# First stage of a hybrid decoder step: other places for transposes, squares and the copies of the norm weight's row

### What is the reference?

```python
def rms_norm(x, g):
    xf = x.astype(jnp.float32)
    y = xf * lax.rsqrt(jnp.mean(xf * xf, axis=-1, keepdims=True) + NORM_EPS)
    return (y * g.astype(jnp.float32)).astype(x.dtype)

def decoder_layer(x, ...):                 # x (B, T, 1024)
    h = rms_norm(x, ln1)
    rq, rk, rv, rg, aq, ak, av, gr, ga = jnp.split(h @ w_in_l, split_idx, axis=-1)
    # retention over rq, rk, rv, rg; dilated window attention in three groups over aq, ak, av;
    # both projected, gated, summed, projected, added to x
    # RMSNorm -> squared-ReLU MLP -> add; gated per-layer embedding -> add
# then a last RMSNorm; outputs y, retention states, window K/V buffers
```

### Which lines change?

Two dictionaries now say before which projection a tile is transposed (`TURN_AT`) and squared (`SQUARE_AT`). Transposes, before two tiles ahead of the group 0 projections only, are now placed also between projections of group 1 and of queries and keys; the first projection follows its own tile's transpose. The small matmuls and copies of `tables` come before the second projection and not behind it, with the square of tile 2 behind the copies on ScalarE. The two copies of the norm weight's row from PSUM to `gt1` go from ScalarE to VectorE.

```diff
--- before.py
+++ after.py
@@ -443,6 +443,12 @@
         if t % 4 == 3:
             FIRST += [("v", 1, t - 3 + i) for i in range(4)] + ([qk_item(t - 3 + i) for i in range(4)] if t < 8 else [])
     FIRST += [("smV", 0), ("smV", 1)]
+    TURN_AT = {("v", 0, 1): (1,), ("v", 0, 2): (2, 3), ("v", 1, 2): (4,), ("v", 1, 3): (5,), qk_item(1): (6,), qk_item(2): (7,),
+               ("v", 0, 6): (8,), ("v", 0, 7): (9,), ("v", 1, 5): (10,), ("v", 1, 7): (11,), qk_item(5): (12,), qk_item(7): (13,),
+               ("v", 0, 10): (14,), ("v", 0, 11): (15,), ("v", 1, 9): (16,)}
+    SQUARE_AT = {("v", 0, 0): (1,), ("v", 0, 2): (3,), ("v", 1, 0): (4,), ("v", 1, 1): (5,), ("v", 1, 2): (6,), qk_item(0): (7,),
+                 ("v", 0, 4): (8,), ("v", 0, 5): (9,), ("v", 1, 4): (10,), ("v", 1, 5): (11,), qk_item(4): (12,), qk_item(5): (13,),
+                 ("v", 0, 8): (14,), ("v", 0, 9): (15,), ("v", 1, 8): (16,)}
 
     def rows_out(it):
         if it[0] == "v":
@@ -899,15 +905,12 @@
         pe.wait_ge(*at("cf"))
         pe.wait_ge(*at("cb"))
         turn_x(0)
-        turn_x(1)
         for it in FIRST:
-            if it[0] == "v" and it[1] == 0:
-                t = it[2]
-                if t + 2 < 17:
-                    turn_x(t + 2)
-            pe_project(it)
+            for t in TURN_AT.get(it, ()):
+                turn_x(t)
             if it == ("v", 0, 1):
                 tables()
+            pe_project(it)
         pe_scores(0)
         pe_scores(1)
         for s in range(NIT):
@@ -1228,25 +1231,17 @@
 
         A.dma_start(out=grow, in_=ln1g[0:1, 0:512]).then_inc(*c_gt("gr", by=16))
         A.dma_start(out=grow2, in_=ln1g[0:1, 512:1024]).then_inc(*c_gt("gr", by=16))
-        for i in range(2):
-            act.wait_ge(*at("gtp", i))
-            A.copy(out=gt1[:, 512 * i:512 * (i + 1)], in_=bank(bank_of["gt", i])).then_inc(*act_ev("gt", i))
         square(0)
-        square(1)
-        square(2)
         turned(0)
-        square(3)
-        turned(1)
         for it in FIRST:
-            if it[0] == "v" and it[1] == 0:
-                t = it[2]
-                if t + 2 < 17:
-                    turned(t + 2)
-                if t + 4 < 17:
-                    square(t + 4)
-            act_project(it)
+            for t in SQUARE_AT.get(it, ()):
+                square(t)
+            for t in TURN_AT.get(it, ()):
+                turned(t)
             if it == ("v", 0, 1):
                 tables()
+                square(2)
+            act_project(it)
         act_probs(0)
         act_probs(1)
         for s in range(NIT):
@@ -1590,6 +1585,9 @@
             V.scalar_tensor_tensor(out=hb[t % 2][0:rows, :], in0=xt[t % NX][0:rows, :], scalar=st0[t % 4][0:rows, 2:3],
                                    in1=gt1[0:rows, :], op0=ALU.mult, op1=ALU.mult).then_inc(*dve_h("h", t))
 
+        for i in range(2):
+            dve.wait_ge(*at("gtp", i))
+            V.tensor_copy(out=gt1[:, 512 * i:512 * (i + 1)], in_=bank(bank_of["gt", i])).then_inc(*dve_h("gt", i))
         for t in range(17):
             scaled(t)
         for it in FIRST:
```

### What did one profiled run look like?

How to read it: one execution, slowest core, us unless ns; L and a number is a source line. 1 busy time by engine, 2 the same in 40 slices (tenths; PEclk the granted TensorE clock), 3 DMA queues, 4 the chain that set the end, 5 groups by cost and what they waited for, 6 DMA issues and landing times.

```text
span 1468.2 us, 26697 instructions; the slowest of 8 cores (1457.3 to 1468.2 us)
## 1 busy us (share of the span) xinstructions
PE 1386.1 (94%) x8972; PEld 749.2 (51%) x9083; DVE 831.3 (57%) x1602; ACT 596.6 (41%) x1317; POOL 282.4 (19%) x343
## 2 busy tenths in 40 slices
PE   5999989999699989999999999999999999999996
PEld 2445656666454444445555555555455455444443
DVE  2224447777846565554443356455755756747786
ACT  4555436666346556673222235422022021021665
POOL 2111215444404345442000011100000000000111
PEclk9999999999799999999999999999999999999999
DMA  9553253341642224107311062949999999991122
GB/s 216 139 89 108 93 114 88 65 91 39 128 105 88 69 68 80 38 21 161 84 30 29 1 176 83 150 72 165 168 175 147 178 150 174 150 150 47 65 81 87
DMA packets 51532, 152.72 MB, mean 104 GB/s; under 512 B 5692, under 2 KB 27161, under 8 KB 46280
## 3 DMA queue, kind: packets, MB, share of 16 engines
q0 software_dynamic: 8352, 43.52, 20.2%
q10 hardware_dynamic: 1540, 44.00, 15.9%
q1 hardware_dynamic: 41508, 63.49, 14.7%
HBM read 173.67 MB, written 64.81 MB: 162 GB/s over the span
## 4 chain that ended last, share of the span: by engine, by line
PE 86%; DVE 5%; issue 3%; ACT 2%; DMA 2%; POOL 1%; SPq 0%; another core or an unknown queue 0%; DVEq 0%; ACTq 0%; POOLq 0%
PE psum L286 76%; DMA xu<-x 2%; PE psum L710 1%; PE psum L653 1%; PE psum L679 1%; POOL sm L1970 1%; DVE sm L1845 1%; PE psum L293 1%; PE psum L784 1%; PE psum L1094 0%; PE psum L1033 0%; DVE xb L1771 0%; PE psum L692 0%; PE psum L744 0%; PE psum L826 0%
## 5 line engine op out<-in xcount | busy, mean ns | idle before, releaser
L286 PE MATMUL psum<-h2T,wm 128*128 128x411 bf16 (+1 forms) x1280 | 226.0, 339 | 5.3 <-DMA wm<-w_up 4.2
L286 PE MATMUL psum<-wm,rT 128*128 128x512 bf16 x996 | 221.5, 379 | 1.7 <-DVE xb L1762 0.2
L1342 ACT ACTIVATE rl<-psum 128x411 f32<-128x411 f32 (+1 forms) x160 | 82.0, 513 | 315.8 <-PE psum L286 315.7
L1771 DVE TENSOR_TENSOR xb<-psum,xb 128x512 f32<-128x512 f32 x256 | 174.9, 690 | 36.4 <-DVE xb L1771 29.7
L286 PE MATMUL psum<-wr,hT 128*128 128x512 bf16 x738 | 174.0, 381 | 4.5 <-issue 1.8
L286 PEld LDWEIGHTS psum<-h2T,wm 128*128 128x128 bf16 x1280 | 124.5, 98 | 105.1 <-issue 8.7
L1780 DVE TENSOR_TENSOR rT<-psum,rl 128x411 bf16<-128x411 f32 (+1 forms) x160 | 93.7, 586 | 131.7 <-ACT rl L1342 131.7
L286 PEld LDWEIGHTS psum<-wm,rT 128*128 128x128 bf16 x1024 | 99.5, 98 | 117.3 <-issue 1.1
L286 PE MATMUL psum<-hT,wqk 128*128 128x512 bf16 x610 | 146.7, 381 | 3.1 <-ACT q1T L1154 1.6
L286 PE MATMUL psum<-hT,t1w 128*128 128x411 bf16 (+1 forms) x640 | 118.3, 337 | 1.7 <-ACT sg L1393 1.7
L286 PEld LDWEIGHTS psum<-wr,hT 128*128 128x128 bf16 x768 | 71.2, 98 | 78.6 <-issue 4.5
(11 more groups left out here) (237 smaller groups left out, 1967.3 us busy)
## 6 DMA issues: line engine op xcount, KB each, us to landing
ks<-ck ACTq DMA_DIRECT2D x16, 1023.5 KB, 37.9
vs<-cv ACTq DMA_DIRECT2D x16, 1023.5 KB, 29.8
wm<-w_up POOLq DMA_DIRECT2D x8, 1024.0 KB, 48.6
wm<-w_dn POOLq DMA_DIRECT2D x8, 1024.0 KB, 42.0
y<-xb SPq DMA_DIRECT2D x16, 512.0 KB, 2.6
kt<-rk SPq DMA_DIRECT2D x17, 432.0 KB, 3.7
xb<-x SPq DMA_DIRECT2D x14, 512.0 KB, 10.1
wr<-w_ret POOLq DMA_DIRECT2D x6, 1024.0 KB, 11.9
```

The costliest lines, as they stand in the source:

```text
L286: ins = T.matmul(out, lhsT=l, rhs=r, start=(i == 0), stop=(i == n - 1))
L1342: A.activation(out=rl[nu % 4][:, 0:w], in_=ps[:, nu % 4, 0:w], func=AF.Relu).then_inc(*act_up("rl", j, fi, bi))
L1771: V.tensor_tensor(out=xv, in0=ps[0:rows, bank_of["dn", j, t, hf], :], in1=xv, op=ALU.add).then_inc(*dve_dn("dadd", j, t, hf))
```

### What were the times without the change?

| what | us |
|---|---|
| median of three executions (1464.77 to 1466.35) | 1466.29 |
| the profiled execution, slowest core (cores 1457.3 to 1468.2) | 1468.2 |
| TensorE busy in it | 1386.1 (94%) |
| VectorE, ScalarE, GpSimd busy | 831.3, 596.6, 282.4 |
| `FIRST` ends and the first scores begin on TensorE | 112.76 |
| x tiles 0 to 15: ScalarE's square of one tile, VectorE's scaling of one | 1.06, 1.28 |
| a projection of eight 128x512 matmuls at 55.22 us | 1.89 |
| busy share of the 16 DMA engines, 13 to 47 us | 1.01 |
| the same, 47 to 55 us | 0.13 |
| issue to landing of a wqk piece (256 KB), median | 14.8 |

### What was predicted before the run?

The prediction took TensorE to bound the kernel, except in its first 36 us, where it waits for tiles. Gains of 5 and 2.5 us, less about 1, made 6.5: 1466.3 - 6.5 = 1459.8 us, range 1455.5 to 1464.3.

### Faster or slower?

The edit cost 0.65% of the run time.

The changed kernel takes 1474.83 us (1473.04 to 1476.47, four executions), against 1466.32 us before on the same chip: a ratio of 1.0065, with a 95% interval of 1.0053 to 1.0077. By the two medians it is 8.5 us slower. The forecast was 1459.8 us, so the sign was wrong. In some executions of every kernel in the later session one die ran at a lower granted clock, and they took longer (1701.83 us, for one, at 0.82 to 0.84); all medians and ratios here leave them out.

What follows compares the result with a forecast made beforehand.

Steps and rivals of the forecast that it cites:

- the sign: Whole kernel: faster, 1459.8 us against 1466.3; chance of faster by over 0.2% 0.82, within 0.2% 0.13, slower 0.05.
- spreading squares and transposes removes most of: Later part of the first stage: most of the transposes' 2.8 us of waits for hb goes, a gain of 2.5 us.
- placed tiles 2 and 3: First stage's start: tile 2's transpose near 26.5 us, tile 3's near 30, third projection near 31 instead of 35.3.
- The early lead: First stage's start: projection 0 and the tables fill waits for tiles 1 and 2; group 1 some 5 us earlier.
- The wait for weights: Query and key projections: their weights' loads are issued behind tile 3, a wait costing about 1 us.
- the full attention stage: Stage behind the first: 79.28 of 80 us busy, its work unchanged, so the lead should reach the end.
- The copies of the norm row: First stage's start: ScalarE no longer copies the norm row (1.07 us), so tile 0 comes about 2 us earlier.
- The way to a slower kernel: First stage: tiles 2 and 3 come serially, query and key weights land late, 1469 us; slower by over 0.2%: 0.05.

### Why was the prediction wrong?

**The main cause.** The change squares tiles 8 to 16 only one or two projections before their transpose. From the start of the square over root and scaling to the start of the transpose the chain needs 3.8 us (4.1 at tile 10), one projection takes 1.73, and the transpose stands ahead of the next projection in TensorE's program, so TensorE stands idle at it. TensorE's waits for the scaled tile behind 48 us rose from 2.8 to 10.8 us on every core. With nothing changed but the squares, those of tiles 8 to 16 two projections earlier and those of tiles 4 to 7 one or two, there were none, and the kernel was faster than the one before: 0.9969 of its time (0.9952 to 0.9987) instead of 1.0065. With the start of the kernel before and only the later places of squares and transposes changed, the loss was all there: first scores at 122.3 us, against 121.9 with the whole change and 114.2 before it.

**The step that failed.** The prediction put "spreading squares and transposes removes most of" the 2.8 us of late waits, a gain of 2.5 us. It took for granted that a spread square comes early enough. The waits grew by 8.0 us, and TensorE's clock fell behind some of them. The stretch from the first query matmul to the first scores grew from 64.9 us to between 73.1 and 76.3, by 8.2 to 11.4 us. The needed sum could be made from the trace before, here core 0, tile 8:

```profile
56.41 1.07 ACT L1211 ACTIVATE jk<-xt 128x1024 bf16<-128x1024 f32 x1
60.22 0.61 PE L890 MATMUL psum<-identb,hb 128*128 128x128 bf16 x8 [0.93 <-DVE hb L1590]
```

Square start to transpose start was 3.8 us, with two projections between them and a wait of 0.93. One projection less is 1.73 us more of waiting, some 2.7 us, and the two dictionaries show one projection at tiles 10, 12 and 16. The changed kernel waited 2.99, 2.64 and 2.61 us there. The prediction placed tiles 2 and 3 by such durations, and not tiles 8 to 16.

**The sizes close.** Three cores of the changed kernel (4, 5 and 7) show no low clock in this stretch and need 73.1 us: 64.9 plus the 8.0 us of added waits is 72.9. Three cores have one low stretch of TensorE's clock and need 74.8, two have two and need 76.2 to 76.3. So each low stretch, at 1.2 GHz instead of 2.4, cost 1.6 to 1.7 us; behind one wait of 2.99 us the next 16 matmuls took 5.30 us and not 3.62. By medians, 8.0 us of added waits and 1.7 for one low stretch, less the 2.0 us by which the queries began earlier, come to the 7.7 us of lag at the first scores. The kernel with the squares two earlier has neither waits nor low stretches there, and all its cores need 61.2 us. Over all runs the clock fell in this stretch only at waits of 2.6 to 3.0 us: 7 times in the changed kernel and 15 times in the one with only the later places changed, of 24 such waits each. Where no wait was over 0.94 us it never fell. The Trainium skill, "TensorE: Matmul & The Clock Gate", section "What's actually happening", says that the clock of the array follows how busy TensorE has been; by that rule the added waits bring the low stretches, and the trace agrees for five cores of eight, while the other three had the same waits and kept 2.4 GHz.

**The early lead, mis-sized.** The prediction had 5 us from the new start (first projection right behind its own tile's transpose, tables ahead of the second, norm row copied by VectorE); the queries began 2.0 us earlier (47.2 against 49.3, medians). Even that is near the scatter: the four kernels with the new start began them at 47.2 to 48.3 us, and of the two with the old start one began them at 49.3 and the other, with the same program up to there, at 48.2. The new start alone, with the later places of the kernel before, left the whole time at 1.0006 (0.999 to 1.0023). The first projection did begin 9.6 us earlier, but what followed was slower than the durations used. On core 6 tile 2's transpose, placed at 26.5 us, came at 29.05, tile 3's, placed at 30, at 32.94, and the third projection, placed at 31, at 33.74. The chain of waits of the changed kernel, core 6 (start, duration, what), says where that went:

```profile
6.00 10.31 DMA wv<-w_v
...
19.17 1.36 PE psum L882 x2
20.53 0.51 PE psum L885 x2
21.05 1.36 PE psum L882 x2
22.41 0.52 PE psum L885 x2
22.93 1.36 PE psum L882 x2
24.29 0.52 PE psum L885 x2
24.81 0.20 PE psum L889
25.00 3.58 PE psum L286 x16
...
29.14 1.16 ACT jk L1214 x2
```

The first projection waited for the second half of its weights, which landed at 16.3 us. The small matmuls of the tables stood on the chain for 5.8 us; the first pair of them took 1.43 us here, and 0.80 on every core of the kernel before. The second projection took 3.57 us (3.3 to 3.6 over the cores) where it took 1.9 to 2.3. Then tile 3 was squared only behind that projection's copy, at 29.14, and TensorE waited 2.88 us for it: the same fault as at the later tiles. On this core the matmuls from 19 to 29 us ran at about half of their later rate, while the granted clock of the trace reads 1.00 there; on four of the eight cores the second and third pair of the tables ran at the full rate. What halves the rate there stays open, and no run tried to change it. Nor did a run separate the order of the tables from the copies on VectorE, whose own share stays open.

**The wait for weights.** The prediction took off about 1 us for a wait for the query and key weights. TensorE has no such wait in the trace of the changed kernel.

**What held.** The lag of the first stage was carried through nearly unchanged, as the full attention stage had suggested: 7.7 us at the scores, 8.1 at the retention projections, the gates and the MLP. The copies of the norm row did leave ScalarE, and tile 0 was transposed at 11.3 us instead of 13.3 (medians), the 2 us that were forecast. The way to a slower kernel that the prediction named was the right kind, a serial chain of square, root, scaling and transpose with TensorE idle, but its cost was looked for at tiles 2 and 3 and not at tiles 8 to 16, and at 1469 us it was too small.

**The transposes' new places do no harm.** With early squares they need 61.2 us from queries to scores, where the kernel before needs 64.9. Of the 3.7 us, 2.8 are its three late waits, which early squares at the old places might have removed as well; no run tried that, so what the new places gain by themselves is not shown.

### What carries over to other kernels?

When work for a later tile is spread between units of a busy engine, count for each tile the latency of its whole chain over the engines against the units that lie between its first step and its use. Here up to 4.14 us against 1.73 a unit asks for three units; at one the wait was 2.6 to 3.0 us, at two up to 0.9, at three or four none. Moving the consumer nearer to its use is free only if the first step of its chain stays early. An engine that is mostly idle, as ScalarE here, can still set the pace by the order of its program; "Perfetto Trace Analysis" of the Trainium skill, section "Optimization Strategy", advises to find what the engine waits for in a gap and to "make those dependencies start sooner, or complete faster". The runs agree with the first half: starting the squares two projections sooner, with no operation made faster, took the 10.8 us of waits away.

### What was not expected of the hardware?

In the changed kernel the same waits, 10.8 us on all eight cores, lowered TensorE's clock behind them on five cores and not on three; with only the later places changed, and waits of 10.1 us, it fell on all eight, from once to three times. In the 12 us from 66 on, core 6 was granted 0.86 and core 4 1.00, with 9.01 and 8.95 us of TensorE's busy time. In the changed kernel a loss from idle time thus differs from core to core by up to 3.2 us (73.1 to 76.3), although each core does the same work. "TensorE: Matmul & The Clock Gate" of the Trainium skill, section "What's actually happening", says that the hardware's watch on activity is free-running and is not started with the kernel. That cores with equal gaps differ would follow from it; no run here shows its phase.
